# Scattering each expert block's output rows with an add to the destination instead of an overwrite

## The edit

The indirect DMA of the scatter gets `compute_op=ALU.add`: it reads the destination's half row, adds the half row from SBUF and writes the sum back, where it wrote the half row alone before. The destination holds zeros, so the values in `slot_outputs` are the same. The order of instructions, the waits, the indices and everything else are unchanged.

```diff
                 pool.sem_inc(rows_asked, 1)
                 pool.indirect_dma_start(slot_halves, bass.IndirectOffsetOnAxis(ap=out_idx[:, 0:1], axis=0),
                                         y_rows[:], None, bounds_check=last_out,
-                                        oob_is_err=False).then_inc(scattered, 16)
+                                        oob_is_err=False, compute_op=ALU.add).then_inc(scattered, 16)
```

## The computation

```python
def moe_ffn(x2d, w_router, b_router, w_up, b_up, w_down, b_down):
    logits = x2d @ w_router + b_router
    top_v, top_e = lax.top_k(logits, 4)
    gates = softmax(top_v)
    # (token, choice) slots are sorted by expert and padded to whole blocks
    def expert_block(args):
        xb, e = args
        hh = xb @ w_up[e] + b_up[e]                       # 1024 -> 2048
        return clamped_swiglu(hh) @ w_down[e] + b_down[e] # 1024 -> 1024
    ys = lax.map(expert_block, (xs, blk_e)) * g_of_slot[:, None]
    return zeros.at[tok_of_slot].add(ys)
```

## Where the time went without the edit

| what | value |
|---|---|
| time, median of 3 runs | 1361.76 us (1359.62 to 1363.31) |
| time of the profiled execution | 1363.97 us |
| its span | 1362.2 us |
| TensorE matmul busy | 1296.0 us (95% of the span) |
| VectorE busy | 918.4 us (67%) |
| ScalarE busy | 279.6 us (21%) |
| GpSimd busy | 123.4 us (9%) |
| mean DMA rate | 344 GB/s |
| hardware queue q1 (weights and other direct DMAs) | 441.56 MB, 79.8% of the 16 DMA engines' span |
| software queue q0 (gathers and scatters) | 7360 packets, 16.79 MB, 3.2% |
| scatters (line 539) | 44 |

### Profiler output for the unedited kernel

How to read it: one execution, slowest core, us unless ns; L and a number is a source line. 1 busy time by engine, 2 the same in 40 slices (tenths; PEclk the granted TensorE clock), 3 DMA queues, 4 the chain that set the end, 5 groups by cost and what they waited for, 6 DMA issues and landing times.

```text
span 1362.2 us, 21430 instructions
## 1 busy us (share of the span) xinstructions
PE 1296.0 (95%) x6338; PEld 525.9 (39%) x6338; DVE 918.4 (67%) x1875; ACT 279.6 (21%) x532; POOL 123.4 (9%) x227
## 2 busy tenths in 40 slices
PE   8999999988989999997999999899999997999997
PEld 6876565553323333332333332233333332333332
DVE  3215246645677878776777777587777775787788
ACT  4331133323111212111111211121121211121122
POOL 2000000000011011010101111010101100110100
PEclk9999989998989999999999999999999999999999
DMA  9405173046999999999999999999999999999995
GB/s 361 117 4 188 32 226 114 32 192 250 395 410 371 423 420 421 411 421 422 418 411 413 418 419 420 416 419 412 420 416 420 419 422 421 420 402 422 412 416 226
DMA packets 91408, 468.94 MB, mean 344 GB/s; under 512 B 11870, under 2 KB 29520, under 8 KB 41074
## 3 DMA queue, kind: packets, MB, share of 16 engines
q1 hardware_dynamic: 75070, 441.56, 79.8%
q0 software_dynamic: 7360, 16.79, 3.2%
q10 hardware_dynamic: 8948, 10.19, 2.2%
HBM read 614.82 MB, written 28.77 MB: 472 GB/s over the span
## 4 chain that ended last, share of the span: by engine, by line
PE 72%; DMA 20%; DVE 4%; SPq 2%; issue 1%; ACT 0%; DVEq 0%; POOLq 0%; POOL 0%; ACTq 0%
PE ps L1965 34%; DMA raw<-in_w_down_dram 19%; PE ps L2066 17%; PE ps L1658 5%; PE ps L1681 5%; PE ps L1905 4%; SPq L584 2%; DMA x_rows<-expert_inputs,row_idx 1%; PE ps L1852 1%; PE ps L1851 1%; PE ps L1636 1%; DVE v_gate L1597 0%; PE ps L1760 0%; PE ps L1843 0%; DVE xT L1485 0%
## 5 line engine op out<-in xcount | busy, mean ns | idle before, releaser
L1965 PE MATMUL ps<-raw,xT 128*64 128x512 f32 x2880 | 635.8, 596 | 19.6 <-DMA raw<-in_w_up_dram 16.5
L1485 DVE STREAM_TRANSPOSE xT<-x_hold 32x64 f32<-32x64 f32 (+1 forms) x688 | 276.4, 402 | 160.2 <-PE ps L1965 138.5
L1965 PEld LDWEIGHTS ps<-raw,xT 128*64 128x64 f32 x2880 | 205.8, 138 | 439.9 <-issue 402.1
L2066 PE MATMUL ps<-raw,aT 128*64 128x512 f32 x1440 | 325.9, 597 | 19.0 <-DMA raw<-in_w_down_dram 15.9
L1485 DVE STREAM_TRANSPOSE aT<-act_g 32x256 f32<-32x256 f32 x360 | 228.4, 635 | 65.3 <-PE ps L2066 53.7
L2066 PEld LDWEIGHTS ps<-raw,aT 128*64 128x64 f32 x1440 | 100.7, 137 | 237.3 <-issue 184.5
L933 ACT ACTIVATE act_s<-act_g 128x512 f32<-128x512 f32 x46 | 29.0, 630 | 649.5 <-DVE act_g L1469 649.5
L539 POOL DMA_INDIRECT slot_outputs<-y_rows,out_idx x44 | 45.2, 1028 | 620.1 <-ACT y_rows L938 619.2
L1281 DVE STREAM_TRANSPOSE bias_up<-up_cols 128x1024 f32<-128x1024 f32 x46 | 57.3, 1245 | 1.6
L1905 PE MATMUL ps<-w_out_sb,mixT 128*128 128x512 f32 x128 | 57.6, 599 | 0.8 <-DVE mixT L1218 0.8
L531 POOL DMA_INDIRECT x_rows<-expert_inputs,row_idx x48 | 50.7, 1057 | 82.6 <-DVE row_idx L1298 47.0
(11 more groups left out here) (380 smaller groups left out, 858.3 us busy)
## 6 DMA issues: line engine op xcount, KB each, us to landing
raw<-in_w_up_dram SPq DMA_DIRECT2D x360, 1024.0 KB
raw<-in_w_down_dram SPq DMA_DIRECT2D x184, 1024.0 KB, 10.5
slot_outputs<-zeros ACTq DMA_DIRECT2D x1, 8320.0 KB, 28.0
raw<-slot_outputs SPq DMA_DIRECT2D x8, 1024.0 KB, 16.1
w_c_cols<-in_w_in_dram SPq DMA_DIRECT2D x1, 4096.0 KB, 31.4
w_out_sb<-in_w_out_dram SPq DMA_DIRECT2D x1, 4096.0 KB, 13.8
w_a_cols<-in_w_in_dram SPq DMA_DIRECT2D x1, 2624.0 KB, 12.8
x_sb<-in_x_prompt_dram SPq DMA_DIRECT2D x4, 512.0 KB, 5.0
```

Of the source, the lines that this page charges most:

```text
L1485: dve.transpose(dst_at(rows_out, group), src_at(rows_in, parity)).then_inc(done, 1)
L1965: ins = mm(ps[SUB * i:SUB * i + SUB, banks[bank], :], rows_in[:, j, :], raw[:, SLOT[j], c:c + HF], start=False, stop=(j == UPU - 1), skip_ ...
L2066: ins = mm(ps[SUB * i:SUB * i + SUB, 2, :], aT[:, j, r, :], raw[:, units[j], D * r + HF * i:D * r + HF * i + HF], start=False, stop=(j == ...
```

## Expected

The prediction took the DMA engines, full with weights in the expert loop, to bound the kernel: 1361.8 us + 21 us x about 0.8 for destination reads + 1 us gave about 1380 us, range 1361 to 1415 us.

## Measured

The kernel now needs 1.6% more time.

| kernel | time, median (lowest to highest) | profiled execution, its span |
|---|---|---|
| before | 1362.53 us (1359.62 to 1364.76, 4 runs) | 1363.97 us, 1362.2 us |
| after | 1385.52 us (1379.01 to 1387.87, 4 runs) | 1383.62 us, 1381.8 us |

The ratio after to before is 1.0162, with a 95% interval from 1.0120 to 1.0204: the change makes the kernel 16 to 28 us slower. The medians lie 23.0 us apart, the spans of the two profiled executions 19.6 us.

What follows compares the result with a forecast made beforehand.

Steps and rivals of the forecast that it cites:

- The DMA engines set the pace: In the expert loop, DMA share is 1.00 to 1.01, so additional DMA work pushes back the weights and TensorE.
- The size: 44 x 0.47 us = 21 us, times about 0.8, plus 1 us: Reading the destination costs as much as the present transfer, 0.47 us of all 16 engines for each of 44 scatters.
- The 0.8: Factor on the 21 us: part may hide in the first 200 us, where TensorE is busy 198.2 us.
- The forecast's 18 us: Total time added to 1361.8 us: 21 us x about 0.8 for the scatters, plus 1 us.
- its two factors: The 21 us for 44 destination reads, and the about 0.8 for a part that may hide.
- Latency costs nothing: In GpSimd's rounds, a scatter landing even 8 us later stays inside the 14.4 us average wait for the next result.
- The tail, 0 to 3 us: At the end the slots' reads wait for the last scatter while the last weights are in flight: 0 to 3 us.
- The strongest way to the other side: Destination reads overlap the weights' packets and TensorE's 95% sets the pace: stays at 1362 us; 0.24 for within 0.3%.

## Afterwards

### Why the prediction was right

The forecast was 1380 us, in a range from 1361 to 1415, with 0.73 for slower; the median is 1385.52 us.

**The DMA engines set the pace.** Right, and this is the main cause of the measured outcome: an adding scatter takes 0.58 us more of all 16 DMA engines than a plain one, 25.5 us for 44, and these engines were already at a share of 1.00 to 1.01, nearly all of it weights. Under the change the share stayed at 1.01 to 1.02, the counted rate over the loop fell from 416 to 408 GB/s, and TensorE's waits for weights rose from 32.4 to 46.4 us. With only half of each weight unit loaded (expert outputs no longer those of the reference), so that the share was 0.66, the adding scatter took 1313.60 us against 1311.88 us with the plain one, and both needed the same 844.60 us for the last 41 rounds. With the full loads and each plain scatter sent twice, so with more DMA work and no add, the kernel took 1385.92 us against 1364.47 us.

**The size: 44 x 0.47 us = 21 us, times about 0.8, plus 1 us.** The forecast took the read of the destination to cost as much as the plain transfer. In packet time it cost 0.58 us, about a quarter more than the 0.46 us that the second plain scatter of each block took. The 0.8, for a part that hides in the first 200 us, isn't borne out as a size. The direction held: from the 3rd scatter on 0.30 us per round were lost in the first 9 rounds and 0.51 us in the other 32. But of the second plain scatter's 20.1 us of packet time nothing hid: the time rose by 21.5 us. For the change the medians give 23.0 of 25.5 us, the two profiled executions 19.15 of 23.8 us over 41 rounds. The forecast's 18 us is 5 us short of the medians and inside the measured 16 to 28 us, so the runs can't say which of its two factors was off. An estimate by bytes comes as close as packet time: a read of the destination as large as the 8.27 MB that a second plain scatter adds takes 19.9 us at the 416 GB/s of the kernel before.

**Latency costs nothing.** Right. The scatter landed 2.1 us later and GpSimd's instruction took 0.58 us longer, and GpSimd still waited 12.8 us per round for the next result. With GpSimd idled for 7.9 us ahead of each gather and 8.5 us behind it, and no DMA added, the kernel took 1364.37 us against 1364.47 us.

**The tail, 0 to 3 us.** It was 0: from the last scatter to the end of the span both kernels take 57.1 us.

**The strongest way to the other side** was that TensorE's 95% sets the pace and the read hides among the weights' packets, so that the time stays. It did not stay. With half of each weight unit loaded the DMA engines were idle for about a third of the time, TensorE was busy for 200.00 of 200 us, and there the adding scatter cost nothing that could be told from noise (1.7 us).

The section "SDMA does more than copy" of the Trainium skill's page "DMA: Bandwidth & Descriptors" states that units inside the DMA engines, in line with the data, can combine two streams elementwise, by an add among others. The trace is in keeping with a second stream, with 64 more packets per scatter beside 80 for a plain one, but doesn't show what they carry. The section gives no price. Whether the 0.58 us are the read of the destination or the add stays open; no run separated them. So does whether the loss goes by packets or by bytes.

### What to carry to other kernels

An accumulating DMA isn't a free way to write: even onto zeros, beside a full stream of weights, a scatter cost 2.3 times the packet time of the plain one (0.46 + 0.58 against 0.46 us). Look first at the DMA share of the stretch. At 1.0 about all of the additional work came back in the end time (23.0 us for the adding scatters, 21.5 us for a second plain one); at 0.66 none did. The counted bytes don't show the cost of an add: queue q0 had 16.79 MB with the plain scatter and 16.80 MB with the adding one. The queue's share does (3.2% and 5.0%), and so does its number of packets (7360 and 10176). A second plain write of the same rows cost about as much as the add, so budget an add like one more transfer of its rows; whether that holds for other sizes of row wasn't tested.

### What was unexpected

- Packet time isn't a fixed price. With the halved loads the change raised queue q0 from 3.8% of 1313.5 us to 7.0% of 1310.4 us, 41.8 us, against 25.5 us under the full stream, and the time didn't rise beyond noise. The share of a queue tells the cost only where the engines are full, and there only roughly: 25.5 us of packet time with an add cost 23.0 us, 20.1 us without one cost 21.5 us.
- With small fills put behind each indirect DMA, each followed by a drain instruction, the first drain held GpSimd for 5.6 to 5.7 us in the round shown, where the later pairs of fill and drain took 0.35 us each (1.75 us for five). So an indirect DMA may occupy GpSimd well beyond the 1.04 us that the trace counts as busy. This was seen only in the run with the idle fills, and its cause wasn't tested.
